# K transposed by DMA inside SBUF in place of TensorE and ScalarE, and score products of two groups put together

## The diff under test

K is transposed by DMAs of SyncE's queue from KK to the K tiles, without TensorE, PSUM or ScalarE. Each group takes two transposing DMAs (three for group 0, since the backward direction starts with the two context chunks). Within a group the chunks now lie in order of n, and `kt_place` finds a chunk's slot. The two K tiles still take turns; the last head's groups 2 to 4 get tiles and semaphores of their own. Groups 0 and 1 of the next head are issued ahead of the last store of the present one. The score products of one step are issued as all the deep ones (128 rows) of two groups and then all the narrow ones (64 rows). The output block 3, which shared bank 3, no longer waits for the copies.

```diff
--- before.py
+++ after.py
@@ -146,6 +146,8 @@
         QQ = [A.bf16(2 * NT).rearrange("p (d t) -> p d t", d=2) for _ in range(2)]
         KK = [A.bf16(2 * NT).rearrange("p (d t) -> p d t", d=2) for _ in range(2)]
         KT = [A.bf16(1024).rearrange("p (d q k) -> p d q k", d=2, k=128) for _ in range(2)]
+        KTL = [arena_t[:, a:b].bitcast(BF16).rearrange("p (d q k) -> p d q k", d=2, k=128)
+               for a, b in ((17408, 17920), (19712, 20224), (17920, 18176))]
         vT = [A.bf16(NCH * 256).rearrange("p (n v) -> p n v", v=256) for _ in range(2)]
         GO = [A.bf16(NT) for _ in range(2)]
         Sbf = [A.bf16(NCH * 128).rearrange("p (n v) -> p n v", v=128) for _ in range(2)]
@@ -258,8 +260,10 @@
         o_mm, o_gt, o_add, o_sq, o_ln, o_rstd, o_fin = [sem("o_" + n) for n in ("mm", "gt", "add", "sq", "ln", "rstd", "fin")]
         ld_wq, ld_wv = [sem("ld_wqa"), sem("ld_wqb")], sem("ld_wv")
         st_O = [[sem("st_O%d%s" % (i, g)) for g in "ab"] for i in range(2)]
-        p_pj, p_v, p_tr, p_M, p_sc, p_pv, p_o, p_ss = [sem("p_" + n) for n in ("pj", "v", "tr", "M", "sc", "pv", "o", "ss")]
-        a_ev, a_kt, a_ln, a_E, a_sq, a_rl, a_rt = [sem("a_" + n) for n in ("ev", "kt", "ln", "E", "sq", "rl", "rt")]
+        p_pj, p_v, p_M, p_sc, p_pv, p_o, p_ss = [sem("p_" + n) for n in ("pj", "v", "M", "sc", "pv", "o", "ss")]
+        ld_kt = [sem("ld_kt0"), sem("ld_kt1")]
+        ld_ktl, ktl_had = [ld_c2, ld_vec, ld_rows], (16, 32, 64)
+        a_ev, a_ln, a_E, a_sq, a_rl, a_rt = [sem("a_" + n) for n in ("ev", "ln", "E", "sq", "rl", "rt")]
         v_v, v_scan, v_Q, v_K, v_T, v_P, v_ro, v_O = [sem("v_" + n) for n in ("v", "scan", "Q", "K", "T", "P", "ro", "O")]
         v_ex, g_FR, g_S, a_S = [sem(n) for n in ("v_ex", "g_FR", "g_S", "a_S")]
         c_seq = sem("c_seq")
@@ -311,6 +315,8 @@
                 e.dma_start(out=adbs[ps, 0:3, :], in_=rows_d[0, ROW_ADAB[1]:ROW_ADAB[1] + 3072].rearrange("(a q c) -> q a c", q=64, c=16)).then_inc(ld_mr, 16)
                 e.dma_start(out=adbs[ps, 3, :], in_=rows_d[0, ROW_ADAB[0] + 2048:ROW_ADAB[0] + 3072].rearrange("(q c) -> q c", c=16)).then_inc(ld_mr, 16)
                 e.dma_start(out=ngs[ps, :], in_=rows_d[0, ROW_NG[1]:ROW_NG[1] + 1024].rearrange("(q c) -> q c", c=16)).then_inc(ld_mr, 16)
+
+        def sp_mod_store(e):
             e.wait_ge(f_add, 1)
             e.wait_ge(f_gs, 1)
             for r in range(2):
@@ -338,10 +344,48 @@
             for src, dst in rows:
                 e.dma_start(out=dst, in_=src[0].partition_broadcast(128)).then_inc(ld_fin, 16)
 
+        def kt_tile(h, u):
+            return KTL[u - 2] if h == NH - 1 and u >= 2 else KT[(5 * h + u) % 2]
+
+        def kt_runs(u):
+
+            m = 4 if u < 4 else 2
+            if u == 0:
+                return [(0, 0, 4, 0), (1, 0, 2, 0), (1, 16, 2, 2)]
+            return [(0, 4 * u, m, 0), (1, 20 - 4 * u - m, m, 0)]
+
+        def kt_place(u, d, n):
+            return [q0 + n - n0 for dd, n0, m, q0 in kt_runs(u) if dd == d and n0 <= n < n0 + m][0]
+
+        def kt_sem(h, u):
+            return ld_ktl[u - 2] if h == NH - 1 and u >= 2 else ld_kt[(5 * h + u) % 2]
+
+        def kt_loaded(h, u):
+
+            k = 5 * h + u
+            if h == NH - 1 and u >= 2:
+                return ktl_had[u - 2] + 16 * len(kt_runs(u))
+            return sum(16 * len(kt_runs(i % 5)) for i in range(k % 2, k + 1, 2))
+
+        def sp_kt(e, h, u):
+            k = 5 * h + u
+            if u == 0:
+                e.wait_ge(v_K, 8 * h + 8)
+            if h == NH - 1 and u == 2:
+                e.wait_ge(v_Q, 8 * NH)
+                e.wait_ge(a_E, 4 * NH)
+            if k >= 2 and not (h == NH - 1 and u >= 2):
+                e.wait_ge(p_M, (k - 2) // 5 * 9 + min(2 * ((k - 2) % 5) + 2, 9))
+            for d, n0, m, q0 in kt_runs(u):
+                e.dma_start(out=kt_tile(h, u)[:, d, q0:q0 + m, :], in_=KK[h % 2][:, d, n0 * 128:(n0 + m) * 128],
+                            transpose=True).then_inc(kt_sem(h, u), 16)
+
         def o_out(h):
             return QQ[h % 2][:, 0, :] if h < NH - 2 else GO[h % 2]
 
         def sp_heads(e):
+            sp_kt(e, 0, 0)
+            sp_kt(e, 0, 1)
             for h in range(NH):
                 if 1 <= h <= 8:
                     L, nb = MODQ[h - 1]
@@ -349,15 +393,28 @@
                     e.dma_start(out=mrow_d[L][:, nb * 512:(nb + 1) * 512], in_=stage_m[0:2, :]).then_inc(st_wm, 16)
                 if h == 9:
                     sp_mod_rows(e)
+                if h == NH - 1:
+                    for u in range(2, 5):
+                        sp_kt(e, h, u)
+                    sp_fin_rows(e)
+                    break
+                sp_kt(e, h, 2)
                 if h == NH - 2:
                     load_wo0(e, 0)
+                sp_kt(e, h, 3)
+                sp_kt(e, h, 4)
+                if h == 9:
+                    sp_mod_store(e)
+                if h == NH - 2:
                     load_wo0(e, 1)
                     load_ot0_early(e)
-                if h == NH - 1:
-                    sp_fin_rows(e)
+                    sp_kt(e, h + 1, 0)
+                    sp_kt(e, h + 1, 1)
+                    continue
                 for b, blk in enumerate(BO):
-                    if h >= NH - 2:
-                        break
+                    if b == 4:
+                        sp_kt(e, h + 1, 0)
+                        sp_kt(e, h + 1, 1)
                     s0, sz = TBS[blk]
                     e.wait_ge(v_O, 5 * h + b + 1)
                     e.dma_start(out=o0_d.rearrange("j p h t -> p h j t")[:, h, s0 // 128:(s0 + sz) // 128],
@@ -833,25 +890,11 @@
                                   start=(kc == 0), stop=(kc == 7))
             mm.then_inc(p_v, 1)
 
-        def pe_kt(e, h, u):
...
         def pe_M(e, h, m):
-            k = h * 5 + m // 2
+            u = m // 2
             bk = pb[4 + m % 2]
             if m % 2 == 0:
-                e.wait_ge(a_kt, k + 1)
+                e.wait_ge(kt_sem(h, u), kt_loaded(h, u))
             if m == 0:
                 e.wait_ge(v_v, 9 * (h // 2) + 9)
             if m >= 2:
@@ -861,36 +904,40 @@
             for jj in range(2 if m < 8 else 1):
                 for di, d in enumerate(DIRS):
                     n = ORDER[d][2 * m + jj]
-                    mm = e.matmul(bk[:, (jj * 2 + di) * 128:(jj * 2 + di + 1) * 128], lhsT=KT[k % 2][:, di, (2 * m + jj) % 4, :],
+                    mm = e.matmul(bk[:, (jj * 2 + di) * 128:(jj * 2 + di + 1) * 128], lhsT=kt_tile(h, u)[:, di, kt_place(u, di, n), :],
                                   rhs=vT[(h // 2) % 2][:, n, (h % 2) * 128:(h % 2) * 128 + 128], start=True, stop=True)
             mm.then_inc(p_M, 1)
 
-        def pe_scores(e, h, q):
+        def score_chunks(q):
             blk, c2_ = SCU[q]
-            bk = pb[6 + q % 2]
-            if q == 0:
-                e.wait_ge(v_v, 9)
-                e.wait_ge(v_Q, 8 * h + 8)
-                e.wait_ge(v_K, 8 * h + 8)
-            if q < 2:
-                if h > 0:
-                    e.wait_ge(v_ro, 5 * (h - 1) + 1 + q)
-                if 0 < h < NH - 1:
-                    e.wait_ge(a_ev, 20 * (h + 1) + 2 + q)
-            else:
-                e.wait_ge(v_P, 9 * h + q - 1)
+            n0 = TBS[blk][0] // 128 + c2_
+            return [((n0 + cc) * 128, cc * 256) for cc in range(2)]
+
+        def pe_scores(e, h, qs_):
             Q, K = QQ[h % 2], KK[h % 2]
-            n0 = TBS[blk][0] // 128 + c2_
-            for cc in range(2):
-                t0, o0 = (n0 + cc) * 128, cc * 256
-                e.matmul(bk[:, o0 + 64:o0 + 128], lhsT=K[:, 0, t0:t0 + 128], rhs=Q[:, 0, t0 + 64:t0 + 128], start=True, stop=True)
-                e.matmul(bk[:, o0 + 128:o0 + 192], lhsT=K[:, 1, t0:t0 + 128], rhs=Q[:, 1, t0:t0 + 64], start=True, stop=True)
-            for cc in range(2):
-                t0, o0 = (n0 + cc) * 128, cc * 256
-                e.matmul(bk[0:64, o0:o0 + 64], lhsT=K[:, 0, t0:t0 + 64], rhs=Q[:, 0, t0:t0 + 64], start=True, stop=True)
-                mm = e.matmul(bk[64:128, o0 + 192:o0 + 256], lhsT=K[:, 1, t0 + 64:t0 + 128], rhs=Q[:, 1, t0 + 64:t0 + 128],
-                              start=True, stop=True)
-            mm.then_inc(p_sc, 1)
+            for q in qs_:
+                bk = pb[6 + q % 2]
+                if q == 0:
+                    e.wait_ge(v_v, 9)
+                    e.wait_ge(v_Q, 8 * h + 8)
+                    e.wait_ge(v_K, 8 * h + 8)
+                if q < 2:
+                    if h > 0:
+                        e.wait_ge(v_ro, 5 * (h - 1) + 1 + q)
+                    if 0 < h < NH - 1:
+                        e.wait_ge(a_ev, 20 * (h + 1) + 2 + q)
+                else:
+                    e.wait_ge(v_P, 9 * h + q - 1)
+                for t0, o0 in score_chunks(q):
+                    e.matmul(bk[:, o0 + 64:o0 + 128], lhsT=K[:, 0, t0:t0 + 128], rhs=Q[:, 0, t0 + 64:t0 + 128], start=True, stop=True)
```

(41 more changed lines are left out.)

## The program it belongs to

```python
def step(S, inp):
    qc, kc, gc, vc = inp
    b = jnp.cumsum(gc, axis=2)
    ...
    scores = jnp.einsum('bhtk,bhsk,bhtsk->bhts', qc, kc, decay)
    o = (jnp.einsum('bhts,bhsv->bhtv', scores, vc)
         + jnp.einsum('bhtk,bhkv->bhtv', qc * jnp.exp(b), S))
    b_last = b[:, :, -1:, :]
    S = (jnp.exp(b_last[:, :, 0, :])[..., None] * S
         + jnp.einsum('bhsk,bhsv->bhkv', kc * jnp.exp(b_last - b), vc))
    return S, o
```

## The kernel as it stood

| | us |
|---|---|
| time, median of three (lowest, highest) | 1833.91 (1833.02, 1837.85) |
| the profiled execution, slowest core: span | 1837.0 |
| the profiled execution, fastest core: span | 1827.2 |
| TensorE busy (share) | 1586.0 (86%) |
| VectorE busy | 1520.2 (83%) |
| ScalarE busy | 1276.3 (69%) |
| GpSimd busy | 561.4 (31%) |
| line 809, the projections of the heads, busy | 537.0 |
| SyncE's DMA queue, packets' share of 16 engines' span | 15.0% |
| GpSimd's DMA queue, the same | 24.6% |

### Its profile

How to read it: one execution, slowest core, us unless ns; L and a number is a source line. 1 busy time by engine, 2 the same in 40 slices (tenths; PEclk the granted TensorE clock), 3 DMA queues, 4 the chain that set the end, 5 groups by cost and what they waited for, 6 DMA issues and landing times.

```text
span 1837.0 us, 35370 instructions; the slowest of 8 cores (1827.2 to 1837.0 us)
## 1 busy us (share of the span) xinstructions
PE 1586.0 (86%) x10464; PEld 852.7 (46%) x10464; DVE 1520.2 (83%) x1956; ACT 1276.3 (69%) x1795; POOL 561.4 (31%) x744
## 2 busy tenths in 40 slices
PE   1799999999999999999988998887777777757987
PEld 0366556666566665566655444333233232322433
DVE  2776887988789888888877765499999999997986
ACT  2766667766678667777765333699999999998522
POOL 1034443445334444443442000032342342332000
PEclk9699999999999999999997998999999999988989
DMA  9522154431346323443238553224334334336256
GB/s 207 128 33 45 32 78 66 74 55 32 62 66 92 41 41 56 60 66 55 37 119 192 161 201 123 29 42 67 47 57 63 48 59 61 48 57 196 65 152 198
DMA packets 161778, 152.15 MB, mean 83 GB/s; under 512 B 100772, under 2 KB 133668, under 8 KB 159798
## 3 DMA queue, kind: packets, MB, share of 16 engines
q0 software_dynamic: 77216, 62.79, 24.6%
q1 hardware_dynamic: 81304, 78.69, 15.0%
q10 hardware_dynamic: 3072, 8.39, 1.5%
HBM read 164.20 MB, written 40.30 MB: 111 GB/s over the span
## 4 chain that ended last, share of the span: by engine, by line
PE 47%; DVE 17%; issue 16%; ACT 14%; POOLq 2%; POOL 2%; DMA 1%; DVEq 1%; ACTq 0%; SPq 0%
PE ps L809 21%; PE ps L732 6%; PE ps L684 5%; DVE arena L1859 4%; PE ps L832 3%; DVE arena L1853 3%; DVE arena L1825 3%; PE ps L1079 2%; ACT arena L1380 2%; ACT arena L1274 2%; ACT arena L1385 2%; POOLq L477 2%; ACT arena L1414 2%; DVE arena L1602 1%; PE ps L847 1%
## 5 line engine op out<-in xcount | busy, mean ns | idle before, releaser
L809 PE MATMUL ps<-arena 128*128 128x512 bf16 (+1 forms) x2560 | 537.0, 360 | 13.9 <-ACT arena L1228 5.4
L809 PEld LDWEIGHTS ps<-arena 128*128 128x128 bf16 x2560 | 241.0, 98 | 245.7 <-issue 32.3
L510 POOL TENSOR_SCALAR arena<-arena,small 128x512 f32<-128x512 f32 (+1 forms) x160 | 201.6, 1263 | 317.4 <-ACT arena L1236 316.5
L1079 PE MATMUL ps<-arena 128*128 128x512 bf16 (+1 forms) x640 | 179.5, 402 | 78.6 <-ACT arena L1380 63.2
L1380 ACT ACTIVATE arena<-ps,rgvh 128x512 f32<-128x512 f32 (+1 forms) x320 | 181.1, 655 | 25.1 <-DVE arena L1825 16.1
L1602 DVE SCALAR_TENSOR_TENSOR arena<-arena,small,ps 128x128 f32<-128x128 f32 x512 | 148.1, 339 | 20.7 <-ACT arena L1274 5.1
L585 POOL TENSOR_TENSOR arena<-arena 128x2048 f32<-128x2048 f32 x14 | 65.9, 4705 | 323.9 <-DVE arena L1835 323.9
L1021 PE MATMUL ps<-arena 128*128 128x512 bf16 (+1 forms) x640 | 132.7, 368 | 28.5 <-DVE arena L1786 25.5
L530 POOL TENSOR_SCALAR arena<-arena,small 128x128 bf16<-128x128 f32 x352 | 126.0, 375 | 99.2 <-DVE arena L1602 51.8
L1236 ACT ACTIVATE arena<-ps 128x512 f32<-128x512 f32 (+1 forms) x160 | 85.5, 554 | 100.4 <-PE ps L809 100.2
L1079 PEld LDWEIGHTS ps<-arena 128*128 128x128 bf16 x640 | 54.1, 104 | 202.9 <-issue 195.1
(11 more groups left out here) (175 smaller groups left out, 3237.8 us busy)
## 6 DMA issues: line engine op xcount, KB each, us to landing
arena<-hgw POOLq DMA_DIRECT2D x32, 512.0 KB, 9.9
arena<-adaw POOLq DMA_DIRECT2D x12, 1024.0 KB, 10.9
arena<-x SPq DMA_DIRECT2D x4, 2048.0 KB, 31.9
arena<-rgw POOLq DMA_DIRECT2D x32, 256.0 KB, 9.4
arena<-x SPq DMA_DIRECT2D x16, 512.0 KB, 6.0
x<-arena SPq DMA_DIRECT2D x16, 512.0 KB, 3.1
arena<-x SPq DMA_DIRECT2D x64, 128.0 KB, 3.7
out<-arena ACTq DMA_DIRECT2D x64, 128.0 KB, 2.4
```

Source lines behind the costliest of these rows:

```text
L510: e.tensor_scalar(out=sv, in0=sv, scalar1=c1v[:, h:h + 1], scalar2=c0v[:, h:h + 1], op0=ALU.mult, op1=ALU.add).then_inc(g_FR, 1)
L809: mm = e.matmul(pj_bank(h, t)[:, 0:sz], lhsT=wq[:, kc, i * 128:(i + 1) * 128], rhs=hT0[:, kc, s0:s0 + sz], start=(kc == 0), stop=(kc == 7))
L1079: mm = e.matmul(PU[u % 3][:, 0:sz], lhsT=axb[hh % 2][:, (axi * 2 + d) * 2 + ic, ao * 128:(ao + 1) * 128], rhs=xcb[hh % 2][:, ic, s0:s0 + s ...
```

## Expected

The prediction took TensorE to bound the heads stage: 1834 - 32 (transposes) - 6 (score products) = 1796 us. It gave back about 8 us, to forecast 1804 us, range 1786 to 1850 us.

## Timing with the edit

Run time went up by 1.7%.

The changed kernel took 1863.09, 1864.47 and 1867.84 us, against 1833 us before. The ratio is 1.017, with a 95% interval of 1.0147 to 1.0193: 1.7% slower. The forecast was 1804 us with a range to 1850 us.

The account below looks back on a forecast made before the run.

Parts of the forecast that it names:

- every later group 4 to 7 projection steps: Heads stage, K groups after group 0: 4 to 7 projections of 1.7 to 1.8 us, 7 to 12 us, for transposes to arrive.
- the way to the slower side: At each K group, transposing DMAs well over 10 us make TensorE wait; kernel near 1880 us; all slower outcomes 0.26.
- The rival: Slow transposing DMAs: TensorE's waits for K cost some 3 us more per head than saved; near 1880 us; slower 0.26.
- the first group start when the last keys are written: Each head's group 0: issue before the first projection, use only behind step 7's projections, so its DMA transposes have time.
- putting the deep and narrow products of two groups together: Score products in the heads: fewer changes of form save 0.1 us per pair, four times per head, some 6 us.
- The transposes' 32 us: Heads stage: 36 transposes per head leave TensorE, about 2.0 us per head, 32 us over 16 heads.
- The heads' stage is bound by TensorE: Heads stage, 700 to 760 us: TensorE busy 58.30 us of 60, VectorE 52.49 us, ScalarE 44.52 us.
- ScalarE's copies were off the path: Heads stage: removed copies, 925 ns each, five per head, 4.6 us per head, on an engine that is not the busiest.

## Review

### Why the prediction was wrong

**The main cause.** The kernel became 1.7% slower because in heads 0 to 7 a load of modulation weights was issued between the two transposing DMAs of the last K group, 0.5 us behind the first. With both in flight, the second transpose took 7.2 to 9.3 us to land in place of 2.5 us (core 3). TensorE, which from the group's issue on had 5.2 us of other work (measured in one head), stalled for 3.9 to 5.5 us in each of these heads, and around the end of each stall it ran at half clock for 3.4 to 6.8 us. With that load alone moved behind the projection weights, the changed kernel took 1823.67 us instead of 1864 us; the same move in the kernel before changed nothing that was measured (ratio 1.0009, 0.9999 to 1.0019); with the load put into six more heads the changed kernel took about 1902 us.

The Trainium skill, page "DMA: Bandwidth & Descriptors", section "Issuing engines are not separate DMA queues", says that DMAs from different engines run on the same 16 DMA engines and interleave. The trace agrees as far as it goes: SyncE issued the transpose, GpSimd the load, and with the load in flight the landing went from 2.5 us to as much as 9.3 us. How the packets of the two took turns it does not show.

**The time that the last group has.** The prediction gave every later group 4 to 7 projection steps of 1.7 to 1.8 us, 7 to 12 us, and so put nothing into its sum for waits on K. That step failed for the last group. Its tile comes free at step 15, and steps 16 to 19 are the block of 256 tokens, whose eight matmuls take 1.05 us, not 1.75 us. From its issue at 284.5 us TensorE had work until 289.7 us, that is 5.2 us. The second transpose is issued 1.2 us behind the first and lands 2.5 us after the start of its own issue if nothing stretches it, which makes 3.7 us and leaves about 1.5 us. That was enough in heads 8 to 14, where its landings took 2.3 to 3.0 us and TensorE did not wait, and not enough for 7.2 to 9.3 us. The prediction did name a transposing DMA that takes well over 10 us, by itself or while it shares the DMA engines with the weight loads, as the way to the slower side, with 1880 us, and gave all that is slower 0.26. The mechanism came true with less than 10 us, because the time to cover it was 5.2 us; the prediction did not look at which loads are issued at that moment.

**The stall priced without the clock.** The rival was priced by waits alone. Between the changed kernel and the one with the load moved, on core 3, heads 0 to 8 differ by 45 us (483.5 to 438.4 us), of which the waits for K are 31 us (36.6 to 5.5 us). The other 14 us are put down to the stretches at half clock, 47.8 and 3.4 us long in all; this is what is left over, and no run separates it. The Trainium skill, page "TensorE: Matmul & The Clock Gate", section "Part 1: The HAM clock gate", says that the array runs at 1.2 GHz after idleness and at 2.4 GHz after sustained work. The trace agrees: TensorE was busy for 0.70 us of 6 us, and over the next 7 us the mean granted clock was 0.61.

**Group 0 does not start ahead of the head's projections.** The prediction let the first group start when the last keys are written, "before the head's first projection". In one head of core 3 before, the last keys were written at 704.4 us, 0.6 us ahead of the first transposes at step 5, since VectorE writes them between the outputs of the head before. The first state product came 5.3 to 8.1 us behind the keys in all heads but the first and the last; after the change, it took 4.8 to 6.6 us from the first issue of the group's three transposes to their last landing. So this group has hardly any room either; TensorE waited 0.4 to 2.3 us for it in five heads. In the last head, which has no projections to cover it, it waited 4.5 us, and the head's last state product started 18.5 us behind the keys instead of 15.4 us.

**The score products were mis-sized.** The prediction took 6 us for putting the deep and narrow products of two groups together. With the new order alone, the kernel before took 1825.70 us, some 10 us less (ratio 0.9943, 0.9918 to 0.9967).

**The transposes' 32 us.** The prediction counted the 2.0 us per head of TensorE's transposes as gained nearly in full. The changed kernel with the load moved took 1823.67 us, and the kernel before with the score order alone 1825.70 us: in the time of the slowest core, the DMA transposes gained nothing over the score order that stands clear of the noise. The heads did get shorter. On core 0 of these two, which both had their first keys at 137.2 us, heads 0 to 8 are 12.5 us shorter with DMA transposes (450.0 to 437.5 us), about 1.6 us per head, so the size per head was nearly right. Heads 8 to 15 are equal (376.1 and 376.2 us), and there the kernel with DMA transposes has a wait of 5.7 us for head 8's group 0. The last head's last state product starts 3.4 us later, and what follows from there takes 5.0 us more (845.9 to 850.9 us).

**The cores of a pair drift apart.** Half of the cores did gain more, and the metric does not show it. In every execution with DMA transposes that counts for the times above, cores 0 and 1, 2 and 3, 4 and 5, 6 and 7 end 9 to 25 us apart, with a median of 16 to 19 us by kernel; in the kernels without them it is 0 to 13 us, with a median of 4 to 5 us. With the load moved, the quicker core of a pair takes 1803.9 us on average against 1816.0 us with the score order alone, 12 us less, and the slower one 1819.5 us against 1819.8 us. The time of the kernel is that of the slowest core, so it shows none of the 12 us. The same holds for the changed kernel itself: against the kernel before, its quicker cores are 17 us slower (1826.5 to 1843.3 us) and its slower ones 30 us (1830.7 to 1860.7 us), so 13 us of the slowdown are this drift. A part of it stands behind the heads: in the profiled execution with the load moved, TensorE waits 6.0 to 9.6 us on the slower core of each pair for the stored head outputs to be read back, and at most 2.2 us on the other. Why one core of each pair has this wait was not isolated.

**What was right.** The heads' stage is bound by TensorE, and where no load collides, a head got 1.8 us shorter (heads 8 to 15, core 3: 381.1 to 368.8 us for seven, the new score order's part among it). That ScalarE's copies were off the path was not tested alone. The 20.4 us by which core 3's span grew add up: 4.8 us less up to the first keys, which vary from 132.5 to 139.0 us among the cores before as well, 29.0 us more in heads 0 to 8, 12.3 us less in heads 8 to 15, 3.1 us more in the last head's state products, and 5.3 us more behind them.

### What to carry to other kernels

When work moves from an engine to a DMA, list for each transfer the time between its issue and its first use in the shortest case (the small block, the last iteration), and every other transfer that is issued in that time. A transfer that otherwise lands in 2.5 us took 7.2 to 9.3 us here beside a megabyte load. Moving that load, which had slack, out of the window changed nothing in the kernel before and gave back 41 us in the changed one, with one new collision of 5.6 us taken into account; so look at what the moved load meets as well. TensorE ran at half clock around the end of each of the eight stalls here, so count more than the stall. And where the metric is the slowest core, look at all cores: a gain that half of them have does not show in it.

### What was not expected of the hardware

A transposing DMA inside SBUF was quick: each of a group's two or three transfers occupied SyncE's queue for about 1.2 us (median), and its median landing was 2.5 us after the start of its issue (core 3). Beside the megabyte load it took up to 9.3 us, and in the kernel with that load moved 11.2 us beside it, another load, stores and casts at once. The order of score products of 128 and of 64 rows had a price: with the order changed and the same 16 products, two groups took a median of 0.57 instead of 0.80 us (core 0), and the kernel 10 us less.
